# Head values computed by token, two heads at a time, and the first loads split over two queues

**Profiler page.** The page is one execution under the profiler, slowest core; times in us unless marked ns, Lnnn a source line. Parts: engine busy times, 40 slices in busy tenths (PEclk is TensorE's granted clock), DMA queues, the critical chain, the costliest instruction groups (busy, mean ns, idle before and its releaser), DMA issues.

```text
span 365.7 us, 6159 instructions; the slowest of 8 cores (363.3 to 365.7 us)
## 1 busy us (share of the span) xinstructions
PE 351.7 (96%) x2042; PEld 290.9 (80%) x2042; DVE 254.0 (69%) x484; ACT 201.2 (55%) x318; POOL 9.3 (3%) x17
## 2 busy tenths in 40 slices
PE   6999999999999999999999999999999989999893
PEld 5788798987888888888888988898787765578672
DVE  1698479786885785577659557877459557798623
ACT  3793747537726725462654348274365338675922
POOL 2100300000000000000000000000000010000000
PEclk9699999999999999999999999999999999999999
DMA  6995183201311310131122013122307999930001
GB/s 136 342 328 193 50 196 121 95 23 59 115 59 58 117 57 2 57 115 60 57 86 89 2 58 117 57 87 87 116 3 228 326 335 289 347 142 2 0 2 57
DMA packets 12014, 42.72 MB, mean 117 GB/s; under 512 B 1248, under 2 KB 1520, under 8 KB 11856
## 3 DMA queue, kind: packets, MB, share of 16 engines
q1 hardware_dynamic: 11232, 39.35, 32.6%
q0 software_dynamic: 752, 2.99, 3.2%
HBM read 41.81 MB, written 0.52 MB: 116 GB/s over the span
## 4 chain that ended last, share of the span: by engine, by line
PE 89%; ACT 3%; DVE 3%; issue 2%; DMA 2%; DVEq 0%; SPq 0%; ACTq 0%
PE ps L457 17%; PE ps L459 16%; PE ps L458 16%; PE ps L481 7%; PE ps L568 7%; PE ps L514 4%; PE ps L742 4%; PE ps L482 3%; PE ps L532 2%; DMA x_raw<-x_t 2%; PE ps L504 2%; PE ps L468 2%; PE ps L778 1%; PE ps L542 1%; PE ps L830 1%
## 5 line engine op out<-in xcount | busy, mean ns | idle before, releaser
L457 PE MATMUL ps<-h,w_hi 128*128 128x512 f32 x224 | 89.9, 401 | 0.0
L459 PE MATMUL ps<-h,w_lo 128*128 128x512 f32 x224 | 87.5, 391 | 0.0
L458 PE MATMUL ps<-h,w_hi 128*128 128x512 f32 x224 | 87.2, 389 | 0.0
L459 PEld LDWEIGHTS ps<-h,w_lo 128*128 128x128 f32 x224 | 42.0, 188 | 9.1
L457 PEld LDWEIGHTS ps<-h,w_hi 128*128 128x128 f32 x224 | 42.1, 188 | 8.5 <-issue 0.2
L458 PEld LDWEIGHTS ps<-h,w_hi 128*128 128x128 f32 x224 | 42.1, 188 | 8.2 <-issue 0.2
L1252 DVE TENSOR_TENSOR w_lo<-raw,w_hi 128x1024 fp32r<-128x1024 f32 x33 | 39.8, 1220 | 2.2 <-ACT w_hi L914 2.0
L481 PE MATMUL ps<-h,w_hi 128*128 128x384 f32 x128 | 38.7, 369 | 0.2 <-issue 0.2
L914 ACT CAST w_hi<-raw 128x1024 fp32r<-128x1024 f32 x34 | 35.1, 1038 | 1.5 <-PE ps L459 1.5
L482 PE MATMUL ps<-h,w_lo 128*128 128x192 f32 x128 | 32.1, 251 | 0.0
L1351 DVE TENSOR_TENSOR fs<-ps,rstd 128x1024 f32<-128x1024 f32 x8 | 9.8, 1224 | 23.8 <-PE ps L459 19.6
(11 more groups left out here) (263 smaller groups left out, 644.9 us busy)
## 6 DMA issues: line engine op xcount, KB each, us to landing
raw<-weights SPq DMA_DIRECT2D x38, 512.0 KB, 4.2
w_q<-weights SPq DMA_DIRECT2D x4, 1024.0 KB, 11.7
x_raw<-x_t SPq DMA_DIRECT2D x7, 512.0 KB, 11.8
raw<-weights SPq DMA_DIRECT2D x1, 2048.0 KB, 11.4
w_gate_late<-weights SPq DMA_DIRECT2D x1, 2048.0 KB, 23.3
w_out<-weights SPq DMA_DIRECT2D x1, 2048.0 KB, 28.8
w_q<-weights SPq DMA_DIRECT2D x1, 2048.0 KB, 14.8
raw<-weights SPq DMA_DIRECT2D x1, 1024.0 KB, 15.1
```

Source lines behind the costliest of these rows:

```text
L457: pe.matmul(dst, w[0], v[0], start=start, stop=False)
L458: pe.matmul(dst, w[0], v[1], start=False, stop=False)
L459: return pe.matmul(dst, w[1], v[0], start=False, stop=stop)
```

**Starting point.**

- Time, median of 3 runs: 370.31 us (369.81 to 370.65)
- Profiled execution: its time / its span: 367.36 us / 365.7 us
- TensorE (PE) busy: 351.7 us, 96%
- VectorE (DVE) busy: 254.0 us, 69%
- ScalarE (ACT) busy: 201.2 us, 55%
- PE in the chain that ended last: 89%
- Granted clock by core: 0.988 to 0.998
- Granted clock from 10 to 20 us, elsewhere: 0.70, 0.96 to 1.00

**Computes.**

```python
proj = h @ w_in
q_raw, f_raw, i_raw, gate = jnp.split(proj, 4, axis=-1)
q, v = silu(to_heads(q_raw)), to_heads(i_raw)
log_f = logaddexp(log(lb), log1p(-lb) + log_sigmoid(to_heads(f_raw)))
k = (1 - lb) * sigmoid(-to_heads(f_raw))
b = cumsum(log_f, axis=3)                       # inside chunks of 64
# state over the chunks before: sum of decayed k (x) v; inside a chunk: causal scores @ v
o = o_inter + o_intra
o = o * rsqrt(mean(o * o) + eps) * gn_gain
return (o * silu(gate)) @ w_out
```

**Change tried.** Values are now computed with the tokens on the output's partitions: h is the loaded (stationary) operand, 128 tokens at a time, and the weights of two heads, 256 columns, stream past it. A block "i" now holds half of the rows of both heads of a pair. So v_dim, VectorE's scaling of it and the transposes of values are gone; ScalarE evicts each 128 x 256 tile straight to v_tok and applies rstd of the token as a scale for each partition, for which rstd is transposed once. Heads are worked on in pairs: f, q, g of both, then their values. The first stage computes f of heads 0 and 1 instead of f and i of head 0. The first piece of weights and the columns are loaded from ScalarE's queue instead of SyncE's, and VectorE casts that piece instead of ScalarE. The last heads' products and the output projection are interleaved anew.

```diff
-A_ORDER = ([("f", 0), ("i", 0), ("f", 1), ("q", 0), ("g", 0), ("i", 1), ("q", 1), ("g", 1)]
-           + [(kind, h) for h in range(2, HEADS - 1) for kind in "fiqg"]
-           + [(kind, HEADS - 1) for kind in "qgfi"])
+A_ORDER = [("f", 0), ("f", 1), ("i", 0), ("i", 1), ("q", 0), ("g", 0), ("q", 1), ("g", 1)]
+for first in range(2, HEADS, 2):
+    A_ORDER += [(kind, h) for h in (first, first + 1) for kind in "fqg"] + [("i", first), ("i", first + 1)]
 ...
+    def local_ps(i):
+
+        return ps[:, 2 + i, :]
+
+    def value_tile_ps(t):
+
+        return ps[:, 4 + t // 2 % 2, t % 2 * PAIR:(t % 2 + 1) * PAIR]
+
+    def key_turn_ps(p):
+
+        return proj[0] if p == HEADS - 2 else turn_ps
 ...
             load_x(0, S.first_tokens_loaded, TOKEN_HALVES[0])
-            sp.dma_start(cols[:], columns).then_inc(S.cols_loaded, 16)
-            sp.dma_start(raw[:, 0:EARLY_BLOCKS, FIRST], weights[0:EARLY_BLOCKS, :, FIRST].rearrange("n p c -> p n c"))\
-                .then_inc(S.first_loaded, 16)
 ...
-            def turn_values(p):
-                if p == 0:
-                    pe.wait_ge(S.f_taken, 2)
-                pe.wait_ge(S.v_taken, p + 1)
-                if p:
-                    pe.wait_ge(S.k_tok_ready, p)
-                turn(turn_ps, v_dim, TILES).then_inc(S.v_turned, 1)
+            def value_tile(j, t):
+
+                blocks = (BLK["i", 2 * j], BLK["i", 2 * j + 1])
+                if j and t in (0, 2):
+                    pe.wait_ge(S.k_tok_ready, 2 * j)
+                if t in (4, 6):
+                    pe.wait_ge(S.v_tok_ready, TILES * j + t - 2)
+                tokens = slice(t * P, (t + 1) * P)
+                for k in range(KB):
+                    n = blocks[k // 4]
+                    if t == 0 and k % 4 == 0:
+                        pe.wait_ge(*low_ready(n))
+                    last = three_pass(value_tile_ps(t), (h[:, 0, k, tokens], h[:, 1, k, tokens]),
+                                      part(value_rows(n), ALL, k % 4), k == 0, k == KB - 1)
+                    if t == TILES - 1 and k % 4 == 3:
+                        last.then_inc(S.block_used, 1)
+                if t % 2 and t < TILES - 1:
+                    last.then_inc(S.v_tiles_done, 1)
+
+            def value_tiles(j, tiles):
+                for t in tiles:
+                    value_tile(j, t)
 ...
-            pe.wait_ge(*low_ready(BLK["f", 1]))
-            project_all(BLK["f", 1], turn_ps, 0, range(4))
+            pe.wait_ge(S.consts_loaded, 16)
+            value_tiles(0, range(0, 2))
 
             pe.wait_ge(S.x_summed, KB - 1)
             for half in range(2):
                 last = pe.matmul(ps[:, 6 + half, :], ones[:], acc[:, half * HALF:(half + 1) * HALF],
                                  start=True, stop=True)
             last.then_inc(S.x_mean, 1)
-            project_all(BLK["f", 1], turn_ps, 0, range(4, KB))
-            project_all(BLK["f", 1], turn_ps, 1).then_inc(S.block_used, 1)
-            pe.wait_ge(S.consts_loaded, 16)
+            value_tiles(0, range(2, 4))
+            pe.wait_ge(S.rstd_ready, 1)
+            turn(rstd_turn_ps, rstd, TILES).then_inc(S.rstd_turned, 1)
 ...
+            value_tiles(0, range(4, TILES))
             queries(0)
             gates(0)
-            values(1, 1)
-            turn_values(0)
-            values(1, 0)
-            turn_keys(0)
             queries(1)
-            local_scores(0)
-            prefix_state(0)
             gates(1)
-            head_output(0)
-            for hd in range(2, last_head):
-                forget(hd, 1)
-                if hd == 2:
-                    head_mean(0)
-                turn_values(hd - 1)
-                forget(hd, 0)
-                turn_keys(hd - 1)
-                values(hd, 1)
-                prefix_state(hd - 1)
-                local_scores(hd - 1)
-                values(hd, 0)
-                head_output(hd - 1)
-                queries(hd)
-                head_mean(hd - 1)
-                gates(hd)
-            queries(last_head)
-            turn_values(last_head - 1)
-            gates(last_head)
-            turn_keys(last_head - 1)
-            forget(last_head, 1)
-            local_scores(last_head - 1)
-            prefix_state(last_head - 1)
-            pe.wait_ge(S.q_taken, HEADS)
-            project_all(BLK["f", last_head], proj[0], 0, range(2))
-            head_output(last_head - 1)
-            project_all(BLK["f", last_head], proj[0], 0, range(2, KB)).then_inc(S.block_used, 1)
-            head_mean(last_head - 1)
-            values(last_head, 1)
-            values(last_head, 0)
+            for a in range(2, HEADS, 2):
+                b, j = a + 1, a // 2
+                forget(a, 1)
+                turn_keys(a - 2)
+                forget(a, 0)
+                local_scores(a - 2)
+                prefix_state(a - 2)
+                queries(a)
+                gates(a)
+                head_output(a - 2)
+                forget(b, 1)
+                head_mean(a - 2)
+                turn_keys(a - 1)
+                forget(b, 0)
+                local_scores(a - 1)
+                prefix_state(a - 1)
+                queries(b)
+                gates(b)
+                head_output(a - 1)
+                value_tiles(j, range(0, 2))
+                head_mean(a - 1)
+                value_tiles(j, range(2, 4))
+                if b == last_head:
+                    turn_keys(a)
+                    local_scores(a)
+                value_tiles(j, range(4, TILES))
 ...
             own_out(0)
+            prefix_state(last_head - 1)
             own_out(1)
-            turn_values(last_head)
+            head_output(last_head - 1)
+            turn_keys(last_head)
             halo_out(0)
             halo_out(1)
+            head_mean(last_head - 1)
             own_out(2)
             own_out(3)
-            turn_keys(last_head)
-            halo_out(2)
-            halo_out(3)
             local_scores(last_head)
             prefix_state(last_head)
             own_out(4)
+            halo_out(2)
             head_output(last_head)
             own_out(5)
             head_mean(last_head)
+            halo_out(3)
+            own_out(6)
             halo_out(4)
-            own_out(6)
             halo_out(5)
             own_out(7)
 ...
+            act.dma_start(raw[:, 0:EARLY_BLOCKS, FIRST], weights[0:EARLY_BLOCKS, :, FIRST].rearrange("n p c -> p n c"))\
+                .then_inc(S.first_loaded, 16)
+            act.dma_start(cols[:], columns).then_inc(S.cols_loaded, 16)
 ...
-            act.wait_ge(S.first_loaded, 16)
-            a.copy(w_hi[:, 0:EARLY_BLOCKS, FIRST], raw[:, 0:EARLY_BLOCKS, FIRST]).then_inc(S.first_hi, 1)
 ...
-            def values_by_token(p):
-                act.wait_ge(S.v_turned, p + 1)
-                if p:
-                    act.wait_ge(S.o_done, p)
-                a.copy(v_tok[:].rearrange("p t d -> p (t d)"), turn_ps).then_inc(S.v_tok_ready, 1)
+            def rstd_by_token():
+                act.wait_ge(S.rstd_turned, 1)
+                a.copy(rstd_tok[:], rstd_turn_ps.rearrange("p (t c) -> p t c", c=P)[:, :, 0]).then_inc(S.rstd_tok_ready, 1)
+
+            def values_by_token(j, tiles):
+                if j == 0:
+                    act.wait_ge(S.rstd_tok_ready, 1)
+                else:
+                    act.wait_ge(S.o_done, 2 * j)
+                for t in tiles:
+                    if t < TILES - 2:
+                        act.wait_ge(S.v_tiles_done, (TILES // 2 - 1) * j + t // 2 + 1)
+                    else:
+                        act.wait_ge(S.block_used, used("i", 2 * j + 1))
+                    a.activation(v_tok[:, t], value_tile_ps(t), ACT.Copy, scale=rstd_tok[:, t:t + 1])\
+                        .then_inc(S.v_tok_ready, 1)
 ...
+            dve.wait_ge(S.first_loaded, 16)
+            v.tensor_copy(w_hi[:, 0:EARLY_BLOCKS, FIRST], raw[:, 0:EARLY_BLOCKS, FIRST]).then_inc(S.first_hi, 1)
 ...
-            def take_values(hd):
-                dve.wait_ge(S.block_used, used("i", hd))
-                if hd:
-                    dve.wait_ge(S.v_turned, hd)
-                v.tensor_tensor(v_dim[:], proj[1], rstd[:], ALU.mult).then_inc(S.v_taken, 1)
```

More of the change, by code:

```diff
@@ L73 @@
 SPLIT_SLOTS = 4
+PAIR = 2 * P
 LATE_GROUPS = [BLK_Q, BLK_Q + 2, BLK_Q + 4, BLK_Q + 6, BLK_K, BLK_G, BLK_G + 4, BLK_OUT_B, BLK_OUT_B + 4]
 LATE_SPLIT = [*range(BLK_G, BLK_OUT_B + 8)]
[L78 to L84, removed]
 Z_B = 0
@@ L188, in build @@
     log_sig = sb("log_sig", [P, T])
-    v_dim = sb("v_dim", [P, T])
+    k_tok_at = at[0]
+    x_sq_b = sb("x_sq_b", [P, T])
+    k_tok = sb("k_tok", [P, PRE_TILES, P], offset=k_tok_at)
     run = sb("run", [P, PRE])
@@ L354, in pair_blocks, with value_rows @@
         return hi.rearrange("p (a n) -> p a n", a=2), lo.rearrange("p (a n) -> p a n", a=2)
+    def value_rows(n):
+        hi, lo = split_slot(n)
```

(197 more changed lines are left out.)

116 lines of the change are left out of this document (42 added, 74 removed).

**Effect.** Slower: a run takes 8.7% more time than it did.

| | before | changed |
|---|---|---|
| Time, median of 4 runs | 370.06 us (369.43 to 370.65) | 402.06 us (400.83 to 404.55) |
| Ratio | | 1.0869, 95% interval 1.0834 to 1.0904 |
| Span of the profiled core | 365.7 us | 398.9 us |
| PE busy | 351.7 us, 96% | 360.2 us, 90% |
| Granted clock by core | 0.988 to 0.998 | 0.948 to 0.970 |

The kernel became 32.0 us slower. These lines open the profile's page of the changed kernel; the slices are fortieths of the span, in tenths busy.

What follows compares the result with a forecast made beforehand. The prediction took TensorE to bound the kernel, busy 96% of the span. It summed 370.3 - 1.2 (values) - 0.5 (switches) - 0.7 (start) = 367.9, taken as 368.3 us for new small waits, range 364.5 to 374.5.

Steps and rivals of the forecast that it cites:

- TensorE bounds the kernel; VectorE and ScalarE have slack, so what counts is TensorE's own work.: Where the change acts: TensorE busy 96% of the span, so scaling and copies taken from VectorE and ScalarE bring little.
- new small waits of the order by pairs: Working heads in pairs: allowance for waits that raised the summed 367.9 us to the forecast 368.3 us.
- A matmul of 256 columns takes 121 ns, as the weight load of about 115 ns hides behind it.: Value matmuls: 768 of 256 columns, 93.3 us in all, 6.1 more than before; load floor read from local projections.
- TensorE gains 1.2 us of own work, and half a microsecond at switches.: Values: 6.1 us more matmul time against 7.3 saved on transposes; 0.5 us more gained at stream switches around the turns.
- The start gives back 0.7 us: Kernel start: TensorE's waits of 1.86 us for the weight cast and 0.71 us for x shrink by about 0.7 us.
- The rival named: Value matmuls: loads overlap badly, 130 ns a step, values 12.6 us more, about 374.5 us; slower by over 0.2% given 0.28.

Runs made afterwards that it cites:

- two more moves: On top of the earlier state copy: ScalarE copies keys before the earlier head's normalisation, VectorE takes first local results before the next weights' low parts; 392.21 us, ratio 1.0563.

**Why the prediction was wrong.**

**The measured outcome and its main cause.** 402.06 us against 370.06 us. With the heads in pairs, TensorE stands idle 19.1 us in the stage of the heads where it stood 0.3 us (medians of the cores), and loses 10.6 us more there to the half clock that follows many of the stalls. The order by pairs puts the elementwise chains of both heads (gates, decays, keys, silu) beside the part of TensorE's work that is short, the forget and local projections of the two heads, and leaves VectorE and ScalarE little to do during the values. Busy time in three stretches, changed kernel, and then the kernel before; the columns as in the stretches of 2 us (PE, PEld, DVE, ACT, POOL, clock, DMA share, GB/s):

```profile
79.00:102.00 23.00, 20.85 (x136) 17.89 (x137) 14.77 (x35) 14.13 (x19) 0.00 (x0) 1.00 0.27 92
102.00:127.00 25.00, 21.61 (x145) 18.58 (x143) 22.32 (x51) 14.49 (x22) 0.00 (x0) 1.00 0.25 85
127.00:152.00 25.00, 25.00 (x198) 25.00 (x197) 11.58 (x30) 8.96 (x17) 0.00 (x0) 0.93 0.14 44
```

```profile
79.00:102.00 23.00, 22.91 (x141) 18.85 (x139) 17.47 (x37) 13.98 (x21) 0.00 (x0) 1.00 0.20 69
102.00:127.00 25.00, 25.00 (x139) 21.84 (x138) 18.52 (x40) 14.04 (x21) 0.00 (x0) 1.00 0.24 85
127.00:152.00 25.00, 25.00 (x154) 21.50 (x153) 16.53 (x42) 10.68 (x16) 0.00 (x0) 1.00 0.12 43
```

In the changed kernel the first two stretches are the projections of a pair, where VectorE has 37.1 of 48 us to do and TensorE misses 5.5 us; the third is the values, with VectorE at 11.6 of 25 us. Before, VectorE's load was more even, 76, 74 and 66%, each head's chain ran beside 11 us of forget and 11 us of value matmuls, and TensorE hardly waited. Neither engine is full in the first stretch (VectorE 64%, ScalarE 61%): what is too long there is the chain from one to the other and back, not the sum of its work. In the second, VectorE is 89% busy, and the two are not told apart. The runs show that the length of this chain against TensorE's work beside it, and not one badly placed copy, makes the waits: with ScalarE's copy of the state moved ahead of its long activations, the waits for the state went (11.3 us on core 5), 5.4 us came back for keys, and the kernel took 393.4 us; with two more moves it took 392.2 us and waited for the state and low parts again; with half of the gate chain's tokens left out it took 380.7 us, and from 81 us on, past the first projection of the second pair, TensorE did not wait for either engine in the whole stage. How much is due to the pairs as such and how much to these programs' order is not separated to the end: no run had values by token with heads one at a time.

**"TensorE bounds the kernel; VectorE and ScalarE have slack, so what counts is TensorE's own work."** This is the step that failed, and with it the 0.4 us that the sum had for new small waits of the order by pairs: they were 18.8 us of idle time and 10.6 us of lost clock. The slack was read from shares of the whole span (69% and 55%), and from the order before. It is no slack in the stretch that the new order makes, where the chain from a forget projection to the next head output is a line of waits between two in-order engines: a head's state was complete at about 94.5 us and was copied at 100.64 us, behind the gates of another head, while TensorE had work until 99.2 us. In the kernel before the copy stood behind the gates as well and came 5.0 us after its state, but TensorE had 7.0 us of other work; the new order left it 4.7 us. The Trainium skill's page "TensorE: Matmul & The Clock Gate" calls ScalarE's and VectorE's queues strict FIFO (in its part on the array's architectural detail), and these times agree. The new order of TensorE's program stood in the change, and could have been compared with the chain beforehand.

**"A matmul of 256 columns takes 121 ns, as the weight load of about 115 ns hides behind it."** Right in the step: 120 ns was measured in a stream, 768 x 0.120 = 92 us against 93.3 forecast. The 115 ns for a load alone were not tested, as by the columns alone the step is as long. The way to a slower kernel that was priced, 130 ns a step, did not come.

**"TensorE gains 1.2 us of own work, and half a microsecond at switches."** Right in sign, and as near in size as the count can tell (about 1 us): own work in the stage of the heads is 3.2 us less (235.6 against 238.8 us), of which about 2 us only moved into the output projection, which took 28.1 instead of 26.0 us.

**"The start gives back 0.7 us"**, by loading the first weights from a second queue and casting them on VectorE. Wrong, though it cost nothing that shows. The columns, loaded second from ScalarE's queue, held up the first cast of x (until 10.80 us on the slowest core), and the first projection began at 8.9 instead of 7.9 us as the median of the cores. The first projections still ended at 33.5 us in both kernels. With the start put back alone the kernel took 402.8 us, no different from 402.1.

**The rival named.** The one way to a slower kernel that was priced, 374.5 us, was on TensorE's step time. The clock was left out of the sum altogether: with products that nobody reads put into the stalls before the head outputs, the kernel took 396.5 us, 5.6 us less in spite of some 10 us more of work, since the granted clock in the stage of the heads rose from 0.96 to 0.99. A stall of TensorE thus cost about one and a half times its length here, on average over the stage ((18.8 + 10.6) / 18.8).

**Left open.** After the output projection the kernel runs the same code as before and takes 1.9 us more (up to 3.9 us more in the runs). Two things are new there. On six of the eight cores TensorE waits 0.7 to 1.7 us for a sum over the halo tokens that the kernel before had in time; on the slowest core that sum stands behind a cast of ScalarE that waited 3.55 us for weights to land. And on six of the cores the granted clock is 0.81 for 6 to 12 us, between 348 and 364 us, where the kernel before shows no such stretch on any core. What delays the load and what lowers the clock there, no run isolates.

**What to carry to other kernels.**

When a change reorders the work of an engine that is nearly always busy, price the order before the work: for each result that it will need, follow the chain through the other engines' programs, in their order, and compare it with the work that covers it in the new place. Slack as a share of the span says nothing about that; look at busy time in the stretch that the new order makes. If a wait moves when it is taken away, the work that covers it is too short for the chain. And a wait of 1.3 us or more on TensorE is to be priced with the half clock that may follow it; here it followed 42 of 67.

**What the runs showed of the hardware.**

- Matmuls of 128x256 with a new 128x128 fp32r weight load each go at one in 120 ns at full clock, and at one in about 0.21 us at half clock (127.97 to 128.18 us). The Trainium skill's page "TensorE: Matmul & The Clock Gate", in its part on the back-to-back issue gap, counts 262 cycles for 256 columns, which would be 109 ns for a matmul by itself; measured here, with a weight load for each, are 10% more.
- After a stall of TensorE the granted clock was often 0.5 for some 3 to 7 us: after 20 of 22 stalls of 2.7 us or more, 15 of 28 of 1.7 to 2.3 us, 7 of 17 of 1.3 us. Stalls of the same length thus went both ways, one of 1.34 us with half clock and one of 2.84 us without. With products of ones by ones that nobody reads in the stalls before the head outputs, the clock stayed at 1.00 on all eight cores from 80 us to the end of the first layer.
- A granted clock of 0.81 over stretches of 6 to 12 us appears in the changed kernels, on two cores also from 22 to 32 us. The Trainium skill's page "TensorE: Matmul & The Clock Gate", in its section "Seeing it yourself", names a current limiter at 13/16 (0.8125) of the clock once three cores of a die run dense matmuls, held while the load lasts. The number fits, the condition does not by itself: the kernel before, with all eight cores at dense matmuls and TensorE 96% busy, shows 0.81 on no core, and the changed one only in these stretches.
- A load of 20 KB for the columns, second in ScalarE's queue behind 256 KB of weights and beside the loads of x, was there only at about 10.8 us on the slowest core, having been issued at 1.57 us; the cores' first casts, which waited for it, began at 7.5 to 10.8 us.
